# A top-k search cut into sixteen parts and laid between the dot products of an expert gather

## The chip, the cores and the metric

The kernel runs as one program on one core of a Trainium2 chip. The metric is the device time of one execution in microseconds (us). The kernel before took 3393.23 us, the median of three runs (3381.38 to 3395.39).

## What is computed

The program holds a two-layer block (mixer, attention, Fourier branch, feed-forward) and behind it a second block that ends in a PEER layer, a mixture of 16384 small experts. The change lies in that last layer alone. For 256 tokens, in two blocks of 128, and 8 heads each:

```python
qh = (hb @ w_q).reshape(tb, PEER_HEADS, 2, PEER_HALF)
s1 = jnp.einsum('thd,nd->thn', qh[:, :, 0], keys1)      # 128 scores of the first half
s2 = jnp.einsum('thd,nd->thn', qh[:, :, 1], keys2)      # 128 scores of the second half
v1, i1 = lax.top_k(s1, PEER_TOPK)                       # 16 best of each half
v2, i2 = lax.top_k(s2, PEER_TOPK)
cand = (v1[..., :, None] + v2[..., None, :]).reshape(tb, PEER_HEADS, kk)
best, pos = lax.top_k(cand, PEER_TOPK)                  # 16 best of the 256 pairs
eidx = jnp.take_along_axis(cidx, pos, axis=-1)          # their expert numbers
gates = jax.nn.softmax(best.astype(jnp.float32), axis=-1)
act = jax.nn.gelu(jnp.einsum('td,thkd->thk', hb, u_tab[eidx]), approximate=False)
return jnp.einsum('thk,thkd->td', gates * act, v_tab[eidx])
```

So each token has 8 x 16 = 128 experts, each with a row of 1024 numbers in `u_tab` and one in `v_tab`. The result goes through the residual, a last RMS norm and out.

## The kernel before, in words

**Layout.** The two expert tables are stored side by side, so one row of `experts` is 2048 numbers, 8 KB. Tokens lie on the 128 partitions. One gather (an indirect DMA that GpSimd issues, line 2696) fetches one expert for each of 128 tokens, 128 x 8 KB = 1 MB. There are 256 gathers: 16 units (a unit is one head of one token block, `u`; units 0 to 7 are the first block) with 16 experts each.

**The ring.** Fetched rows lie in a ring of 8 slots (`PEER_RING`, `R`): four in `work`, four in `weight_ring`. Expert `q*R + r` of a unit uses slot `r`; a unit has two halves, `q` = 0 and 1. For each gather:

- GpSimd waits until the matmul of eight gathers before is done (semaphore `product`), copies the expert numbers (line 2692) and issues the gather (line 2696).
- VectorE waits until the rows have landed and takes the dot product with the tokens (line 2717), into `dot`.
- ScalarE takes the Gelu (line 2786), multiplies it by the gate (2788) and spreads it over a diagonal matrix (2793).
- TensorE multiplies this diagonal by the second half of the rows, in two matmuls of 512 columns that each stand as two in the profile (line 2891), and adds up in PSUM over a whole block.

**The search.** The 16 expert numbers of unit `u + 1` are found on VectorE while unit `u` is worked on. `Search` has four steps: `halves` (the 16 best of 128, for both halves of the key, from line 2620), `pairs` (all 256 sums and their 16 best, from 2628), `numbers` (expert numbers from positions, 2637 to 2646; it ends with `ranked`, for which GpSimd waits before the next unit) and `weights` (the softmax, 2653 to 2655; its exponential is ScalarE's line 2660). The steps stand in one piece each ahead of dot products 0, 4, 8 and 12 of a unit. The order is written out by hand:

```python
for r in range(R):
    if searches(u) and r % 4 == 0:
        steps[(q * R + r) // 4]()
    dve.wait_ge(c.gathered[r], ...)
    dve.tensor_tensor_reduce(...)
```

**Gates and dots.** `gate4` and `dot` hold eight values, one half of a unit. Ahead of each half VectorE copies the eight gates (line 2712), and for that waits until ScalarE has made the last diagonal of the half before (`act_out`).

**The end of a token block.** `finish` (lines 2728 to 2735) gates the sum, adds the residual and applies the norm, in turns with ScalarE (2798, 2800). `finish(0)` stands on VectorE between unit 8's body and the loop, `finish(1)` at the very end.

**Units and the loop.** `over_units` writes units 0 to 8 out, runs units 9 to 14 in a hardware loop (`Fori`), and writes unit 15 out. Units 0 to 3 also hold the query products of four heads (`PEER_LATE`, line 2827), unit 5 the turning of the residual rows (lines 2869, 2769).

**Ahead of unit 0.** VectorE copies the first block's tokens, runs `halves` of unit 0, copies the second block's tokens (line 2740), then runs `pairs`, `numbers` and `weights`.

Of the kernel before, what the change touches and what calls it, by code (L numbers as in the profile page):

```python
# [9 lines left out]

# [7 lines left out]
ALU = mybir.AluOpType  # L18
# [3 lines left out]
P = 128  # L22
# [29 lines left out]
PEER_EARLY, PEER_LATE, PEER_ROWS_UNIT = (0, 1, 2, 7), (3, 4, 5, 6), 5  # L52
# [2486 lines left out]
def peer(c, a, out_rows):  # L2539
# [24 lines left out]
    def score_bank(n):  # L2564
# [4 lines left out]
    apart, diag, place, dot, gl, w, gate4, acc, s, v, idx, idf, cand, best, less, pos, sel, eq, ef, small = c.carve(  # L2569
        (R // 2, 2 * D), (R, P), (R,), (R,), (R,), (R,), (R,), (D,),  # L2570
        (2, PEER_N), (2, K), (2, K), (2, K), (1, K * K), (1, K), (1, K), (1, K), (2, K), (K, K), (2, K), (2,))
# [7 lines left out]

    class Search:  # L2580


        def __init__(self, dve, unit):
            self.dve, self.unit, self.n = dve, unit, 0
# [13 lines left out]
        def best16(self, table, values, places, count):  # L2598

            dve = self.dve  # L2600
            for r in range(2):
                part = slice(8 * r, 8 * r + 8)
                for i in range(count):
                    done = self.mark(dve.max(out=values[:, i, part], in_=table[:, i, :]))  # L2604
                self.wait(done)
                for i in range(count):
                    done = self.mark(dve.max_index(out=places[:, i, part], in_max=values[:, i, part], in_values=table[:, i, :]))  # L2607
                self.wait(done)
                if r == 0:
                    for i in range(count):  # L2610
                        done = self.mark(dve.match_replace(out=table[:, i, :], in_to_replace=values[:, i, part],
                                                           in_values=table[:, i, :], imm_value=LOWEST))
                    self.wait(done)
# [11 lines left out]
        def pairs(self):  # L2625

            dve = self.dve
            self(dve.tensor_tensor(cand.rearrange("p h (x y) -> p (h x) y", y=K), v[:, 0, :].unsqueeze(2).to_broadcast([P, K, K]),
                                   v[:, 1, :].unsqueeze(1).to_broadcast([P, K, K]), ALU.add))
            self.best16(cand, best, pos, 1)  # L2630
# [3 lines left out]
        def numbers(self):  # L2634

            dve = self.dve
            self(dve.tensor_scalar(sel_u[:, 0], pos[:, 0, :], 4, None, ALU.logical_shift_right))
            self(dve.tensor_scalar(sel_u[:, 1], pos[:, 0, :], K - 1, None, ALU.bitwise_and))
            self(dve.tensor_copy(ef, sel_u))
            for r in range(2):  # L2640
                self(dve.tensor_tensor(eq, ef[:, r].unsqueeze(2).to_broadcast([P, K, K]),  # L2641
                                       c.constant("iota").unsqueeze(1).to_broadcast([P, K, K]), ALU.is_equal))
                self(dve.tensor_tensor(eq, eq, idf[:, r, :].unsqueeze(1).to_broadcast([P, K, K]), ALU.mult))  # L2643
                self(dve.tensor_reduce(sel[:, r], eq, AX.X, ALU.add))  # L2644
            self(dve.tensor_scalar(sel[:, 0], sel[:, 0], float(PEER_N), None, ALU.mult))
            self(dve.tensor_tensor(experts_u[:, bass.ds(self.unit * K, K)], sel[:, 0], sel[:, 1], ALU.add))
            dve.sem_inc(c.ranked, 1)  # L2647

        def weights(self, head):
# [6 lines left out]
                                   ALU.mult))  # L2656

# [8 lines left out]
    with c.stage() as block:  # L2666
        def searches(unit):
            return not (isinstance(unit, int) and unit == 2 * H - 1)

        def over_units(engine, body, between=None):  # L2670
# [3 lines left out]
            if between:  # L2674
                between()
            with engine.Fori(0, H - 2) as j:
                body(j + (H + 1), 1)
            body(2 * H - 1, 1)
# [25 lines left out]
        def _(dve):  # L2704
            def body(u, t):
                if searches(u):
                    search = Search(dve, u + 1)
                    steps = (search.halves, search.pairs, search.numbers, lambda: search.weights(u + 2))
                for q in range(G):
                    if q or not (isinstance(u, int) and u == 0):  # L2710
                        dve.wait_ge(c.act_out, u * K + q * R)
                    dve.tensor_copy(gate4, gates[:, bass.ds(u * K + q * R, R)]).then_inc(c.vec_done, 1)
                    for r in range(R):
                        if searches(u) and r % 4 == 0:
                            steps[(q * R + r) // 4]()
                        dve.wait_ge(c.gathered[r], u * (16 * G) + (16 * q + 16))
                        dve.tensor_tensor_reduce(out=urows[r], in0=urows[r], in1=tokens[:, t, :], scale=1.0,  # L2717
                                                 scalar=0.0, op0=ALU.mult, op1=ALU.add, accum_out=dot[:, r:r + 1]
                                                 ).then_inc(c.vec_out, 1)

            def finish(t):
                chain = Chain(dve, c.copied)
                chain.n = 6 * t
                dve.wait_ge(c.product, (t + 1) * H * K)
                dve.wait_ge(c.row_copied, 8)
# [342 lines left out]
```

## Time and profile before

| | before |
|---|---|
| median of three runs | 3393.23 us (3381.38 to 3395.39) |
| profiled execution | 3393.63 us |
| its span | 3391.8 us |
| work around the span | 1.8 us |
| mean granted TensorE clock | 0.968 of full |
| gathered rows | 256 x 1 MB = 268 MB |
| first gather issued, last dot product begins | 2718.59 us, 3376.87 us |

The span is the time from the first to the last instruction of the profiled execution, and all positions below are counted from its start. The engines are PE (TensorE matmul), PEld (weight load), DVE (VectorE), ACT (ScalarE), POOL (GpSimd), SP (SyncE). A row of the timeline gives start and duration in us, then engine, line and operation; "idle before" in square brackets is the time in which the engine stood still ahead of the instruction, and what released it.

### The profile page before, as it was taken

What the parts mean: (1) busy time and instruction counts of PE and PEld (TensorE: products, weight loads), DVE (VectorE), ACT (ScalarE), POOL (GpSimd) and SP (SyncE); (2) the same over time, 40 slices, a digit from 0 to 9 for tenths busy, and PEclk for the clock granted to TensorE, in tenths of its full rate; (3) what the DMA queues carried; (4) which work ended last, traced back from release to release, by engine and by line L of the source; (5) the groups of instructions that cost most, each with busy time, mean ns of one, the idle gap of its engine ahead of it and who ended that gap; (6) DMA issues with size and microseconds to landing.
All of it is one profiled execution on the core that took longest, in us unless ns stands there. A gap on an engine that the chain in (4) does not pass through costs nothing. (4 is left out here: it accounts for less than half of the span.)

```text
span 3391.8 us, 31790 instructions
## 1 busy us (share of the span) xinstructions
PE 3135.7 (92%) x11490; PEld 1976.7 (58%) x11490; DVE 1450.9 (43%) x3401; ACT 759.6 (22%) x1765; POOL 423.7 (12%) x576
## 2 busy tenths in 40 slices
PE   6999999999999999998999999989989899877787
PEld 2556555754447644476776668878878754333332
DVE  4333444354242501003223436734028277777775
ACT  2122133320001100002111331010022244434443
POOL 0000000000000000000000000000000066555664
PEclk8999999999999999999999999999998899899889
DMA  6221211254342622233222224469432399999998
GB/s 225 81 69 50 62 50 38 62 198 137 113 172 75 235 75 74 81 115 91 87 93 70 68 75 134 150 235 342 151 123 67 126 381 420 411 410 399 422 398 342
DMA packets 273404, 585.63 MB, mean 173 GB/s; under 512 B 10920, under 2 KB 230952, under 8 KB 233584
## 3 DMA queue, kind: packets, MB, share of 16 engines
q0 software_dynamic: 44592, 343.17, 25.0%
q1 hardware_dynamic: 228672, 240.58, 22.0%
q8 instruction: 90, 1.47, 0.2%
q14 instruction: 50, 0.41, 0.0%
HBM read 582.63 MB, written 1.08 MB: 172 GB/s over the span
## 5 line engine op out<-in xcount | busy, mean ns | idle before, releaser
L1500 PE MATMUL banks<-normed,weight_ring 128*128 128x256 f32 (+1 forms) x2272 | 709.8, 475 | 14.4 <-PEq L298 6.0
L1500 PEld LDWEIGHTS banks<-normed,weight_ring 128*128 128x128 f32 x2272 | 435.5, 192 | 286.6 <-issue 242.8
L754 PE MATMUL banks<-normed,weight_ring 128*128 128x512 f32 (+1 forms) x1280 | 488.1, 537 | 29.7 <-PEq L298 18.4
L1500 PE MATMUL banks<-branches,weight_ring 128*128 128x256 f32 (+1 forms) x1648 | 477.4, 451 | 0.0
L1500 PEld LDWEIGHTS banks<-branches,weight_ring 128*128 128x128 f32 x1648 | 313.1, 190 | 162.0 <-issue 133.9
L754 PEld LDWEIGHTS banks<-normed,weight_ring 128*128 128x128 f32 x1280 | 244.9, 193 | 251.7 <-issue 240.3
L2891 PE MATMUL banks<-work 128*128 128x512 f32 x512 | 273.2, 682 | 107.9 <-ACT work L2793 104.9
L763 PE MATMUL banks<-weight_ring,normed 128*128 128x256 f32 x1408 | 319.3, 383 | 4.6 <-DVE work L1244 4.6
L763 PEld LDWEIGHTS banks<-weight_ring,normed 128*128 128x128 f32 x1408 | 265.3, 191 | 58.9 <-issue 23.9
L400 DVE CUSTOM_DVE_ANT_0 work<-work 128x1024 f32<-128x1024 f32 x188 | 219.1, 1222 | 105.2 <-DMA work<-ada_turned 98.1
L2891 PEld LDWEIGHTS banks<-work 128*128 128x128 f32 x512 | 108.0, 219 | 250.6 <-issue 168.8
L2891 PE MATMUL banks<-weight_ring,work 128*128 128x512 f32 x512 | 234.4, 597 | 15.0 <-ACT work L2793 14.9
L2717 DVE CUSTOM_DVE_ANT_0 weight_ring<-weight_ring,branches 128x1024 f32<-128x1024 f32 x128 | 155.7, 1226 | 111.6 <-DMA weight_ring<-experts,work 108.7
L2891 PEld LDWEIGHTS banks<-weight_ring,work 128*128 128x128 f32 x512 | 94.8, 190 | 128.8 <-issue 89.2
L2717 DVE CUSTOM_DVE_ANT_0 work<-work,branches 128x1024 f32<-128x1024 f32 x128 | 151.7, 1224 | 22.8 <-DMA work<-experts,work 17.4
L2696 POOL DMA_INDIRECT work<-experts,work x128 | 144.5, 1129 | 108.6 <-POOL work L2692 85.1
L2696 POOL DMA_INDIRECT weight_ring<-experts,work x128 | 138.6, 1083 | 103.3 <-POOL work L2692 76.7
L1637 DVE SCALAR_TENSOR_TENSOR stream<-banks,modulation,stream 128x256 f32<-128x256 f32 x48 | 22.7, 483 | 287.9 <-PE banks L1500 287.9
L1689 DVE TENSOR_TENSOR branches<-banks,branches 128x512 f32<-128x512 f32 (+1 forms) x44 | 24.1, 558 | 261.3 <-PE banks L1500 261.3
L1270 DVE TENSOR_REDUCE work<-banks 128x2 f32<-128x1024 f32 (+1 forms) x48 | 50.2, 1046 | 200.2 <-PE banks L866 200.2
L2786 ACT ACTIVATE work<-work 128x1 f32<-128x1 f32 x256 | 51.7, 202 | 310.2 <-DVE work L2717 306.5
L2692 POOL COPY work<-branches 128x1 uint32<-128x1 uint32 (+1 forms) x256 | 106.8, 417 | 112.1 <-DVEq L2647 64.2
(434 smaller groups left out, 2911.9 us busy)
## 6 DMA issues: line engine op xcount, KB each, us to landing
weight_ring<-w_in SPq DMA_DIRECT2D x98, 1024.0 KB, 5.3
work<-ada_turned POOLq DMA_DIRECT2D x43, 1536.0 KB, 8.8
weight_ring<-w_ffn_in SPq DMA_DIRECT2D x44, 1024.0 KB, 5.2
weight_ring<-w_ffn_out SPq DMA_DIRECT2D x20, 1024.0 KB, 5.2
weight_ring<-w_out SPq DMA_DIRECT2D x12, 1024.0 KB, 5.2
weight_ring<-w_br_ml SPq DMA_DIRECT2D x8, 1024.0 KB, 5.7
weight_ring<-w_br_da SPq DMA_DIRECT2D x8, 1024.0 KB, 5.2
weight_ring<-w_br_fn SPq DMA_DIRECT2D x8, 1024.0 KB, 5.3
```

The lines of the kernel that those rows point to most:

```text
L400: last = dve.tensor_tensor_reduce(out=out, in0=slot[:, t, :], in1=self.rows[:, row, :], scale=1.0, scalar=0.0, op0=ALU.mult, op1=ALU.add, ...
L754: last = pe.matmul(proj_bank(tile)[:, since:T], w[:, kk, half * P:(half + 1) * P], c.h[:, kk, since:T], start=kk == 0, stop=kk == KT - 1)
L763: last = pe.matmul(proj_bank(tile)[:, x * CHUNK:(x + 1) * CHUNK], c.h[:, kk, j * P:(j + 1) * P], w[:, kk, :], start=kk == 0, stop=kk == KT ...
L1270: chain(dve.reduce_max(its[:, 6:8], c.psum[:, u:u + 2, 0:keys(i)], AX.X))
L1500: ins = pe.matmul(bank(i)[:, in_bank(p0, p1)], w[:, k - at, half * P:(half + 1) * P], source[:, k, cols(p0, p1)], start=k == 0, stop=k == ...
L1637: dve.scalar_tensor_tensor(out, bank(i + t)[:, in_bank(p, p + 1)], mod[:, gate_tile + t, parts[p][2]:parts[p][2] + 1], out, ALU.mult, ALU. ...
L1689: dve.tensor_tensor(out, bank(B_UP + NF + j)[:, in_bank(0, wide)], out, ALU.mult).then_inc(c.drained, 1)
L2692: pool.tensor_copy(place_u[:, r:r + 1], experts_u[:, bass.ds(u * K + (q * R + r), 1)]).then_inc(c.pool_done, 1)
L2696: pool.indirect_dma_start(out=fetched[r], out_offset=None, in_=a["experts"], in_offset=bass.IndirectOffsetOnAxis(ap=place_u[:, r:r + 1], a ...
L2717: dve.tensor_tensor_reduce(out=urows[r], in0=urows[r], in1=tokens[:, t, :], scale=1.0, scalar=0.0, op0=ALU.mult, op1=ALU.add, accum_out=do ...
L2786: act.activation(gl[:, r:r + 1], dot[:, r:r + 1], ACT.Gelu).then_inc(c.act_done, 1)
L2891: last = pe.matmul(c.banks[2 * t + half][:], diag[:, r, :], vrows[r][:, half * 512:(half + 1) * 512], start=first, stop=isinstance(u, int) ...
```

## The change

- `Search` is cut finer. `halves` now takes in the pairs up to the striking out of the eight best, in eight parts; `numbers` starts with the second eight and has six parts, `weights` is the seventh. A part stands ahead of each dot product.
- The search of a unit starts earlier: `halves` of unit `u + 2` runs in the second half of unit `u`, `numbers` and `weights` of unit `u + 1` in the first half of unit `u`. Before the first unit, the search of unit 0 runs whole, then the second tokens are copied, then `weights` of unit 0 and `halves` of unit 1.
- The exponential on ScalarE moves from expert 8 to expert 4 of a unit.
- `dot` and the gates (`gate_pair`) have 16 places, two sets of eight. VectorE, before it copies eight gates, waits for the half before the last one and not for the last one.
- `finish(0)` is gone as one piece; its steps (`ending(0)`) stand in unit 8 ahead of dot products 3, 5, 7, 12 and 15, and ScalarE's two steps at experts 9 and 14. Its small sums have places of their own. `finish(1)` stays at the end as it was.
- The heads whose query weights are loaded ahead are 0 to 3, before 0, 1, 2 and 7.
- The loop has five units (9 to 13), before six; units 14 and 15 are written out.

```diff
-PEER_EARLY, PEER_LATE, PEER_ROWS_UNIT = (0, 1, 2, 7), (3, 4, 5, 6), 5
+PEER_EARLY, PEER_LATE, PEER_ROWS_UNIT = (0, 1, 2, 3), (4, 5, 6, 7), 5
...
         def halves(self):
             if isinstance(self.unit, int) and self.unit < H:
                 self.dve.wait_ge(c.score_copied, turn_of(self.unit) + 1)
             self.dve.sem_clear(c.searched)
+            self.n = 0
             self(self.dve.tensor_copy(s.rearrange("p i n -> p (i n)"),
                                       scores[:, bass.ds(self.unit * (2 * PEER_N), 2 * PEER_N)]))
-            self.best16(s, v, idx, 2)
+            self.largest(s, v, 0, 2)
+            yield
+            self.locate(s, v, idx, 0, 2)
+            yield
+            self.strike(s, v, 2)
+            yield
+            self.largest(s, v, 1, 2)
+            yield
+            self.locate(s, v, idx, 1, 2)
             self(self.dve.tensor_copy(idf, idx))
...
+            yield
+            self(self.dve.tensor_tensor(cand.rearrange("p h (x y) -> p (h x) y", y=K), ..., ALU.add))
+            self.largest(cand, best, 0, 1)
+            yield
+            self.locate(cand, best, pos, 0, 1)
+            yield
+            self.strike(cand, best, 1)
+            yield
+
+        def numbers(self):
...
+            self.largest(cand, best, 1, 1)
+            yield
+            self.locate(cand, best, pos, 1, 1)
             self(dve.tensor_tensor(less[:, 0, :], best[:, 0, :], best[:, 0, 0:1].to_broadcast([P, K]), ALU.subtract))
             dve.sem_inc(c.shifted, 1)
...
             for r in range(2):
                 self(dve.tensor_tensor(eq, ef[:, r]..., ALU.is_equal))
                 self(dve.tensor_tensor(eq, eq, idf[:, r, :]..., ALU.mult))
+                if r == 0:
+                    yield
                 self(dve.tensor_reduce(sel[:, r], eq, AX.X, ALU.add))
+            yield
...
-            with engine.Fori(0, H - 2) as j:
+            with engine.Fori(0, H - 3) as j:
                 body(j + (H + 1), 1)
-            body(2 * H - 1, 1)
+            for u in (2 * H - 2, 2 * H - 1):
+                body(u, 1)
...
             def body(u, t):
-                if searches(u):
+                parts = [iter(())] * 2
+                if searches(u + 1):
                     search = Search(dve, u + 1)
-                    steps = (search.halves, search.pairs, search.numbers, lambda: search.weights(u + 2))
+                    parts[0] = chain(search.numbers(), search.weights(u + 2))
+                if searches(u + 2):
+                    parts[1] = Search(dve, u + 2).halves()
+                ends = ending(0) if isinstance(u, int) and u == H else {}
                 for q in range(G):
-                    if q or not (isinstance(u, int) and u == 0):
-                        dve.wait_ge(c.act_out, u * K + q * R)
-                    dve.tensor_copy(gate4, gates[:, bass.ds(u * K + q * R, R)]).then_inc(c.vec_done, 1)
+                    if not (isinstance(u, int) and u == 0):
+                        dve.wait_ge(c.act_out, u * K + (q * R - R))
+                    dve.tensor_copy(gate_pair[:, q * R:(q + 1) * R], gates[:, bass.ds(u * K + q * R, R)]).then_inc(c.vec_done, 1)
                     for r in range(R):
-                        if searches(u) and r % 4 == 0:
-                            steps[(q * R + r) // 4]()
+                        next(parts[q], None)
+                        if q * R + r in ends:
+                            ends[q * R + r]()
                         dve.wait_ge(c.gathered[r], u * (16 * G) + (16 * q + 16))
...
+                return {3: first, 5: lambda: gated(1), 7: added, 12: averaged, 15: scaled}
...
             copy_tokens(0)
             search = Search(dve, 0)
-            search.halves()
+            for _ in search.halves():
+                pass
+            assert search.n == IN_HALVES
+            for _ in search.numbers():
+                pass
             copy_tokens(1)
-            search.pairs()
-            search.numbers()
-            search.weights(1)
+            for _ in chain(search.weights(1), Search(dve, 1).halves()):
+                pass
...
                     for r in range(R):
                         at = q * R + r
+                        if at == 4 and searches(u + 1):
+                            exponentials(act, u + 2)
+                        if isinstance(u, int) and u == H and at in (9, 14):
+                            (square if at == 9 else root)(0)
```

## Rows read from the trace of the kernel before

**Rows 1.** The page's slices of the span: what the DMA engines moved.

```profile
GB/s 225 81 69 50 62 50 38 62 198 137 113 172 75 235 75 74 81 115 91 87 93 70 68 75 134 150 235 342 151 123 67 126 381 420 411 410 399 422 398 342
```

**Rows 2.** Busy time by stretch: engines, then granted clock, DMA share, GB/s.

```profile
2724.00:3376.00 652.00, 530.10 (x1239) 238.47 (x1237) 467.73 (x1176) 290.30 (x839) 386.14 (x505) 0.93 1.00 411
3130.00:3230.00 100.00, 78.08 (x154) 32.58 (x155) 76.19 (x198) 45.18 (x129) 63.70 (x80) 0.88 1.01 422
...
2960.00:2980.00 20.00, 18.73 (x43) 7.84 (x41) 15.37 (x44) 6.68 (x22) 12.73 (x18) 0.98 0.95 369
3000.00:3020.00 20.00, 17.15 (x40) 7.16 (x39) 14.09 (x40) 6.30 (x21) 10.94 (x17) 1.00 0.99 390
3100.00:3120.00 20.00, 16.85 (x33) 7.12 (x33) 17.71 (x43) 10.90 (x30) 8.59 (x12) 0.81 0.88 338
3230.00:3250.00 20.00, 16.72 (x32) 6.87 (x32) 13.47 (x31) 10.14 (x28) 13.56 (x17) 0.83 1.00 397
3270.00:3300.00 30.00, 24.80 (x53) 9.99 (x51) 17.34 (x42) 13.58 (x36) 18.05 (x23) 0.94 0.95 371
```

**Rows 3.** Waits of POOL from 2717 us on: total, times, longest.

```profile
POOL work L2692 <- PE banks L2891: 46.2, 28, 6.9
...
POOL work L2696 <- issue: 9.9, 5, 3.4
```

**Rows 4.** Waits of DVE from 2717 us on.

```profile
DVE weight_ring L2717 <- DMA weight_ring<-experts,work: 108.7, 96, 2.2
DVE work L2712 <- ACT work L2793: 33.9, 30, 2.7
```

**Rows 5.** DVE's timeline around finish(0), and around one numbers step.

```profile
3087.31 1.23 DVE L2717 CUSTOM_DVE_ANT_0 weight_ring<-weight_ring,branches 128x1024 f32<-128x1024 f32 x1 [1.26 <-DMA weight_ring<-experts,work]
...
3095.69 0.30 DVE L2620 COPY work<-branches 128x256 f32 x1
...
3099.39 1.23 DVE L2717 CUSTOM_DVE_ANT_0 work<-work,branches 128x1024 f32<-128x1024 f32 x1 [0.18 <-DVE work L2623]
...
3275.23 0.17 DVE L2637 TENSOR_SCALAR work<-work 128x16 uint32<-128x16 uint32 x1
...
3279.39 1.22 DVE L2717 CUSTOM_DVE_ANT_0 work<-work,branches 128x1024 f32<-128x1024 f32 x1 [0.27 <-DVE branches L2646]
```

**Rows 6.** PE's and POOL's timelines behind finish(0).

```profile
3101.84 9.95 PE L2891 MATMUL banks<-work 128*128 128x512 f32 x16 [9.09 <-ACT work L2793]
...
3119.97 7.13 PE L2891 MATMUL banks<-work 128*128 128x512 f32 x16 [1.31 <-ACT work L2793]
...
3105.78 0.18 POOL L2692 COPY work<-branches 128x1 uint32 x1 [6.90 <-PE banks L2891]
```

**Rows 7.** POOL's timeline, the gather with the longest issue wait but one.

```profile
3278.41 0.97 POOL L2696 DMA_INDIRECT work<-experts,work  x1 [3.37 <-issue]
```

**Rows 8.** DMA issues: 1 MB loads of the page, then gathers from 3300 to 3378 us.

```profile
weight_ring<-w_ffn_in SPq DMA_DIRECT2D x44, 1024.0 KB, 5.2
...
weight_ring<-experts,work POOLq DMA_INDIRECT x16, 10.4
```

**Rows 9.** DVE's timeline at the end: the last dot product, the first step behind it.

```profile
3376.87 1.22 DVE L2717 CUSTOM_DVE_ANT_0 weight_ring<-weight_ring,branches 128x1024 f32<-128x1024 f32 x1 [1.24 <-DMA weight_ring<-experts,work]
...
3381.17 1.29 DVE L2728 TENSOR_TENSOR work<-banks,branches 128x512 f32<-128x512 f32 x2 [3.08 <-PE banks L2891]
```

**Rows 10.** POOL and DVE in unit 15, which has no search.

```profile
3344.70 0.72 POOL L2692 COPY work<-branches 128x1 uint32<-128x1 uint32 x1
...
3344.15 1.22 DVE L2717 CUSTOM_DVE_ANT_0 work<-work,branches 128x1024 f32<-128x1024 f32 x1 [1.25 <-DMA work<-experts,work]
```

**Rows 11.** DVE's timeline at the stage's start.

```profile
2709.03 1.29 DVE L2740 COPY branches<-banks 128x512 f32<-128x512 f32 x2
...
2722.47 0.17 DVE L2653 TENSOR_REDUCE work<-work 128x1 f32<-128x16 f32 x1 [5.19 <-ACT work L2660]
...
2726.93 1.23 DVE L2717 CUSTOM_DVE_ANT_0 work<-work,branches 128x1024 f32<-128x1024 f32 x1
```

More of the change, by code:

```diff
@@ L2596, in __call__, with largest, locate, strike @@
             self.wait()
[L2598 to L2613, printed above, removed]
+        def largest(self, table, values, r, count):
+            for i in range(count):
+                done = self.mark(self.dve.max(out=values[:, i, 8 * r:8 * r + 8], in_=table[:, i, :]))
+            self.wait(done)
+        def locate(self, table, values, places, r, count):
+            part = slice(8 * r, 8 * r + 8)
+            for i in range(count):
+                done = self.mark(self.dve.max_index(out=places[:, i, part], in_max=values[:, i, part], in_values=table[:, i, :]))
+            self.wait(done)
+        def strike(self, table, values, count):
+            for i in range(count):
+                done = self.mark(self.dve.match_replace(out=table[:, i, :], in_to_replace=values[:, i, 0:8], in_values=table[:, i, :],
+                                                        imm_value=LOWEST))
+            self.wait(done)
         def halves(self):
@@ L2667, in searches, with over_units @@
         def searches(unit):
-            return not (isinstance(unit, int) and unit == 2 * H - 1)
-        def over_units(engine, body, between=None):
+            return not (isinstance(unit, int) and unit >= 2 * H)
+        def over_units(engine, body):
             for u in range(H):
@@ L2719, in body @@
                                                  ).then_inc(c.vec_out, 1)
[L2721 to L2725, printed above, removed]
-                for half in range(2):
-                    part = slice(half * 512, (half + 1) * 512)
-                    chain.mark(dve.tensor_tensor(acc[:, part], c.banks[2 * t + half][:], gate_row[:, part], ALU.mult))
-                chain.wait()
-                chain(dve.tensor_tensor(xt[:, t, :], xt[:, t, :], acc, ALU.add))
-                dve.wait_ge(c.squared, 2 * t + 1)
-                chain(dve.tensor_scalar(small[:, 0:1], small[:, 0:1], 1.0 / D, EPS, ALU.mult, ALU.add))
-                chain(dve.reciprocal(small[:, 1:2], small[:, 0:1]))
-                dve.wait_ge(c.squared, 2 * t + 2)
-                chain(dve.scalar_tensor_tensor(tokens[:, t, :], xt[:, t, :], small[:, 0:1], gain_row, ALU.mult, ALU.mult))
+                    assert next(parts[q], None) is None
@@ new lines, in ending, with gated, first, added @@
+            def ending(t):
+                steps = Chain(dve, c.copied)
+                steps.n = 6 * t
+                def gated(half):
+                    part = slice(half * 512, (half + 1) * 512)
+                    steps.mark(dve.tensor_tensor(acc[:, part], c.banks[2 * t + half][:], gate_row[:, part], ALU.mult))
+                def first():
+                    dve.wait_ge(c.product, (t + 1) * H * K)
+                    dve.wait_ge(c.row_copied, 8)
+                    gated(0)
+                def added():
+                    steps.wait()
+                    steps(dve.tensor_tensor(xt[:, t, :], xt[:, t, :], acc, ALU.add))
+                def averaged():
+                    dve.wait_ge(c.squared, 2 * t + 1)
+                    steps(dve.tensor_scalar(mean, mean, 1.0 / D, EPS, ALU.mult, ALU.add))
+                    steps(dve.reciprocal(inverse, mean))
+                def scaled():
+                    dve.wait_ge(c.squared, 2 * t + 2)
+                    steps(dve.scalar_tensor_tensor(tokens[:, t, :], xt[:, t, :], mean, gain_row, ALU.mult, ALU.mult))
+                return {3: first, 5: lambda: gated(1), 7: added, 12: averaged, 15: scaled}
@@ L2794, in body, with square, root @@
                                        ).then_inc(c.act_out, 1)
-            def finish(t):
+            def square(t):
                 act.wait_ge(c.copied, 6 * t + 3)
-                act.activation(acc, xt[:, t, :], ACT.Square, accum_out=small[:, 0:1]).then_inc(c.squared, 1)
+                act.activation(acc, xt[:, t, :], ACT.Square, accum_out=mean).then_inc(c.squared, 1)
+            def root(t):
                 act.wait_ge(c.copied, 6 * t + 5)
-                act.activation(small[:, 0:1], small[:, 1:2], ACT.Sqrt).then_inc(c.squared, 1)
+                act.activation(mean, inverse, ACT.Sqrt).then_inc(c.squared, 1)
             copy_query(0)
@@ L2810, in _ @@
             copy_scores(3)
-            over_units(act, body, lambda: finish(0))
-            finish(1)
+            over_units(act, body)
+            square(1)
+            root(1)
         @block.tensor
```

38 lines of the change are left out of this document (19 added, 19 removed).

## The prediction

> **What bounds the kernel now.** I read the page's slices first. The expert stage is the last 8 of 40 slices, and there the DMA engines move about 400 GB/s and more, far above all that comes earlier [rows 1]. Then the busy times by stretch. In an undisturbed stretch of 100 us the core moves 422 GB/s with a DMA share of 1.01, and 421 is what many other stretches show, while DVE is busy for 76 of 100 us, POOL for 64, ACT for 45 [rows 2]. So the stage is bound by the gathers: one takes 1.0486 MB / 421 GB/s = 2.49 us, and 16 of them, a unit, 39.8 us. No engine's work per unit is that long. DVE waits for landed rows in nearly every stretch, 108.7 us in one ring half alone [rows 4], which says the same from its side.
>
> What can be won is then only the time in which the DMA engines have nothing to fetch. From 2724 to 3376 us the mean is 411 GB/s [rows 2]. 652 us x 411 / 421 = 636.5 us would do, so 15.5 us are lost, 0.46% of the run. Five stretches hold most of it, by (421 - rate) / 421 x length: 2960 to 2980 us 2.5 us, 3000 to 3020 us 1.5, 3100 to 3120 us 3.9, 3230 to 3250 us 1.1, 3270 to 3300 us 3.6 [rows 2]. That is 12.6 us; the other 2.9 us are thinly spread.
>
> **Why the queue runs dry.** The waits of POOL name it: it waits 28 times, 46.2 us in all and at most 6.9 us, for the matmul that frees a slot [rows 3]. The clearest case is `finish(0)`. A dot product starts at 3087.31 us, the next at 3099.39 us, as the ending and then the `halves` step (from 3095.69 us) stand between [rows 5]. For 12 us nothing leaves the ring, which holds 8 x 2.49 = 19.9 us of fetching. PE, which stood still for 9.1 us, then comes back at half clock: 16 matmuls take 9.95 us where the same 16 take 7.13 us at 3119.97 us [rows 6], and the granted clock of 3100 to 3120 us is 0.81 [rows 2]. POOL gets its slot at 3105.78 us [rows 6].
>
> The smaller dips have two parts. One is a block of search: the `numbers` step begins at 3275.23 us and the dot product behind it at 3279.39 us, 4.2 us [rows 5], behind a wait for ScalarE that costs 33.9 us over 30 times, 1.1 us each [rows 4]. The other is a wait of POOL for nothing the profile shows, 3.37 us at 3278 us, where the loop ends [rows 7]; the usual one is 0.8 us, so 2.6 us too much.
>
> How much lateness does a full ring bear? From landing to a free slot at least 4.3 us pass: the last dot product starts at 3376.87 us and the matmul behind it is done at 3381.17 us [rows 9]. POOL's copy, wait and gather add 0.18 + 0.8 + 0.97 = 2.0 us [rows 6, 7]. That leaves 19.9 - 6.3 = 13.6 us from issue to landing. A 1 MB load from the other queue needs 5.2 us [rows 8], my bound for the least. So a full ring bears 8.4 us. In the last unit the measured time is 10.4 us [rows 8], so it bore only 5.2 us there. Blocks of 4 us plus 1 us of wait plus 2.6 us on POOL plus a cold PE go beyond that; single ones don't.
>
> **The change part by part.**
>
> *Sixteen parts.* Instructions and bytes stay the same; nothing is computed twice. DVE's load per unit stays at about 0.76 x 39.8 = 30 us. The longest part is reduce, compare, multiply, reduce, 4 x 0.43 + gaps, an estimate of 1.8 us from the 4.2 us of the whole step [rows 5], which has six such instructions and six short ones. With the dot product of 1.23 us it makes 3.0 us against 2.49 us between landings: 0.5 us late, taken back at the next part. So no block over 2 us is left. The two dips without a code wait or ending that I count to the blocks alone, 2960 and 3230 us, are 3.6 us; I take 3 us back. Below, the bound is 0, if they come from something else.
>
> *Two sets.* The 33.9 us of DVE waits go [rows 4]. DVE isn't the bound, so this by itself gives nothing; it removes about 1 us of lateness ahead of each block, which I count as part of the above. If DVE had no cover (it has 24 us in 100), it would be worth 2.1 us per unit.
>
> *The ending of block 0.* `finish(0)` (7.2 us, from the end of the dot product at 3088.54 us to the start of `halves` [rows 5]) is cut up over 12 dot products. Its steps are 0.7 us to 1.3 us; DVE must wait for ScalarE's square and root, which in the new order run at experts 9 and 14 and cost ScalarE table loads. What is queued behind these waits is the next dot product and, behind ScalarE, the diagonals; I allow 3 us of lateness, inside the 8.4 us. The 3.9 us dip goes, and with it the cold PE. The store of the first 0.5 MB, 1.2 us of DMA time at 421 GB/s, stays.
>
> *Code waits.* The waits on POOL stay, one at the end of the loop, now a unit earlier. With a fuller ring 2.6 us lies inside the 8.4 us, and even inside the 5.2 us. The dips at 3000 and 3270 us are 5.1 us; I take back 3.5 us and leave 1.6, as a part of POOL's backlog may never be made up (see the rivals).
>
> *The thin rest* of 2.9 us: I take 0.8 us.
>
> *The start.* The tokens' second copy, 1.29 us in the way of the search of unit 0 [rows 11], moves behind it, so the first gather starts 1.2 us earlier. DVE then waits, as before, for the exponential at 2722.47 us, as ScalarE's order is the same. Behind it stand `weights` and eight parts where before four and a half stood: the first dot product comes about 1.9 us later than 2726.93 us. The gathers in flight (8, at 2 us and more each on POOL, over 16 us from the first issue) don't need a slot before 2733 us, and ScalarE and PE are late there anyhow. I take 1.2 us; the bounds are 0 and 1.3.
>
> *The end*, `finish(1)`, and everything ahead of the stage is unchanged. The swapped heads load the same bytes; head 4 is searched in unit 2 and copied in unit 1, so it isn't late. More code for one unit: nothing on the bound.
>
> Sum: 3 + 3.9 + 3.5 + 0.8 + 1.2 = 12.4 us. The profiled execution took 3393.6 us (span 3391.8 and 1.8 around it), so 3393.6 - 12.4 = 3381.2 us, and this execution lies 0.4 us above the median. I say 3381 us, -0.36%. What the measurement can tell from no change is about 0.5%, 17 us.
>
> **The rivals.**
>
> *A, nearly all comes back.* 15.5 - 1.2 (the store) + 1.2 = 15.5 us: 3378 us. For it speaks that unit 15, which has dot products alone, shows no dip. It is the floor of this mechanism; beyond 0.5% only the measurement's own spread can bring it. Chance 0.2.
>
> *B, the dips stay.* If the dips at 2960, 3000, 3230 and 3270 us hang on POOL's own delays and not on blocks, only `finish(0)` and the start are won: 3.9 + 1.2 = 5.1 us, 3388 us. For it: one dip of two has a long code wait beside it [rows 7]. Against: at 3105.78 us POOL plainly waits for PE. Chance 0.2.
>
> *C, slower: POOL is locked to the dot products.* A copy that takes 0.18 us when free [rows 6] takes 0.72 us at 3344.70 us, and it ends when the dot product that began at 3344.15 us does [rows 10]. So DVE holds POOL up. In unit 15 POOL needs 0.72 + 0.8 + 0.97 = 2.49 us per gather, exactly DMA's pace. Today POOL catches up at 2.0 us during the search blocks, when no dot product runs. With parts between all dot products there is no such time. If the parts hold it up as well, POOL becomes the bound: each 0.1 us over 2.49 costs 256 x 0.1 = 26 us in all. It decides from 2.54 us on, where it eats the 12.4 us. With 2.6 us the net would be 28 - 12.4 = 16 us slower, 3409 us. Against it: in unit 15 the lock let go at just the pace of DMA, and from 3130 to 3230 us, with search, POOL is busy for 0.637 x 2.49 = 1.59 us per gather [rows 2], less than the 0.72 + 0.97 = 1.69 us there. Chance 0.08.
> The Trainium skill, GPSIMD Engine Reference, Specifications, states that GpSimd shares its SBUF interfaces with VectorE and contends with instructions that read two SBUF inputs. The stretched copy beside a dot product of two inputs agrees. By that rule the compare, multiply and add instructions of the search would hold POOL up too, so it speaks for this rival; by its absence the sum above stands.
>
> *My forecast* has 0.52.
>
> **How the numbers follow.** Likeliest 3381 us. A ends at 3378, with the measurement's spread 3375; B at 3388 and up to 3393 with both small terms missing. C is left out above. Range 3374 to 3393. Faster by over 0.5% (under 3376.3 us) needs A and a little more: 0.13. Slower by over 0.5% (above 3410 us) is the stronger half of C: 0.05. Within: 0.82.
>
> **What would show it.** Right: no stretch of 20 us in the stage but the start and the end under 415 GB/s; POOL's waits for PE many and short, none over 3 us; DVE's wait for ScalarE ahead of the gate copy gone; PE's clock at full from 2730 us on; the last dot product 11 to 13 us earlier. Wrong: POOL's cycle above 2.49 us with no wait for PE (C), or a dip at the loop's end as deep as before (B). The prediction fails if POOL's backlog, once lost, isn't made up, or if a dip appears in unit 8, where ending, table loads and search meet.

## The result, and the profile after

The changed kernel took 3398.59 us (median of 20 runs, 3388.43 to 3412.56), the kernel before 3391.11 us in the runs beside it (20 runs, 3381.29 to 3401.45). The ratio is 1.0026, 95% interval 1.0014 to 1.0038. So it is slower by 0.26%, some 7 to 9 us, where 12 us of gain were forecast, and the time lies above the forecast's range. Against the bound of 0.5% for no change it is still "within", but the sign is clear.

The profiled execution took 3396.22 us, its span is 3394.4 us. Spans hide part of the loss here: the stages ahead of the expert stage end earlier or later by up to 17 us from one profile to the next, in kernels that are the same up to there. So I measure the stage by itself, from the start of the first gather to the start of the last dot product. Before: 3376.87 - 2718.59 = 658.3 us. After, POOL's first gather:

```profile
2710.34 1.02 POOL L2720 DMA_INDIRECT work<-experts,work  x1 [0.90 <-POOL work L2716]
```

and on DVE's timeline the first and the last dot product:

```profile
2722.20 1.28 DVE L2746 CUSTOM_DVE_ANT_0 work<-work,branches 128x1024 f32<-128x1024 f32 x1
...
3379.48 1.23 DVE L2746 CUSTOM_DVE_ANT_0 weight_ring<-weight_ring,branches 128x1024 f32<-128x1024 f32 x1 [1.25 <-DMA weight_ring<-experts,work]
```

3379.48 - 2710.34 = 669.1 us, 10.9 us longer. There is one profile of each kernel, so how far this length varies from run to run isn't known. (Lines: 2720 is the gather, 2716 POOL's copy, 2746 the dot product; before they were 2696, 2692 and 2717.)

The slices of the page, granted TensorE clock and GB/s:

```profile
PEclk8999999999999999999999999999999999999999
...
GB/s 225 81 69 50 62 50 38 62 198 137 114 171 75 235 75 76 79 115 96 83 93 75 63 75 134 155 238 335 149 127 64 140 396 418 408 402 411 401 401 326
```

The clock is at full in nearly the whole stage, as forecast: 0.99 from 2730 to 3376 us, where the kernel before had 0.93 [rows 2]. Against [rows 1] the rates are lower in five of the eight slices. The busy times by stretch of 20 us, in the columns of [rows 2], show where:

```profile
2740.00:2760.00 20.00, 20.00 (x58) 10.71 (x57) 12.27 (x33) 6.69 (x22) 13.46 (x16) 1.00 1.00 395
2760.00:2780.00 20.00, 17.78 (x53) 8.82 (x52) 14.78 (x37) 10.77 (x29) 13.95 (x16) 1.00 0.99 390
...
3000.00:3020.00 20.00, 13.61 (x28) 4.46 (x27) 13.11 (x32) 8.90 (x24) 12.23 (x14) 1.00 0.95 367
...
3100.00:3120.00 20.00, 15.66 (x34) 5.50 (x32) 14.56 (x43) 9.91 (x27) 14.34 (x16) 1.00 1.01 421
...
3200.00:3220.00 20.00, 14.50 (x30) 5.13 (x31) 13.02 (x34) 6.29 (x21) 13.62 (x15) 1.00 0.99 378
3220.00:3240.00 20.00, 14.85 (x32) 5.11 (x30) 13.88 (x37) 9.07 (x25) 13.59 (x17) 1.00 0.97 387
```

The deep dip of 3100 to 3120 us (338 GB/s in [rows 2]) is gone. In its place come shallow ones over the whole stage, one right behind the start. DVE is busy for 12 to 15 of 20 us in them: it isn't the bound. The groups of the page say what is (busy time, mean ns of one, idle time before):

```profile
L2720 POOL DMA_INDIRECT work<-experts,work x128 | 158.4, 1238 | 108.9 <-POOL work L2716 81.9
L2720 POOL DMA_INDIRECT weight_ring<-experts,work x128 | 147.5, 1153 | 103.2 <-POOL work L2716 74.3
L2716 POOL COPY work<-branches 128x1 uint32<-128x1 uint32 (+1 forms) x256 | 136.9, 535 | 69.1 <-DVEq L2670 63.3
```

POOL's time per gather is (158.4 + 147.5 + 136.9 + 108.9 + 103.2) / 256 = 2.56 us, above the 2.49 us that DMA needs. The same sum before is 2.35 us. 256 x 2.56 us fill nearly the whole of the 658.8 us from the start of the first gather to that of the last (3369.11 us); before, 46 us of that time were waits for slots. A gather's copy took 417 ns before and takes 535 ns now, with the same number of instructions. POOL's waits confirm that it is the bound; it hardly waits for a slot any more ([rows 3]: 28 times, 46.2 us):

```profile
POOL work L2720 <- POOL work L2716: 79.4, 99, 0.9
...
POOL work L2716 <- PE banks L2943: 4.1, 1, 4.1
```

(A slot is waited for ahead of the copy, L2716. Ahead of the gather, L2720, POOL waits only for its own copy, usually 0.8 us, even where a row names PE as the releaser.)

And a gather now lands a median of 8.1 us after its issue (10.4 us in [rows 8]): the ring's slots stand ready, and POOL is late to fill them.

```profile
weight_ring<-experts,work POOLq DMA_INDIRECT x128, 8.1
```

How it comes about stands in the two timelines of the second dip, POOL first, then DVE:

```profile
3207.21 0.73 POOL L2716 COPY work<-branches 128x1 uint32 x1
3208.74 0.97 POOL L2720 DMA_INDIRECT work<-experts,work  x1 [0.80 <-PE banks L2943]
3209.71 1.11 POOL L2716 COPY work<-branches 128x1 uint32 x1
3211.62 0.96 POOL L2720 DMA_INDIRECT work<-experts,work  x1 [0.79 <-PE banks L2943]
```

```profile
3206.67 1.23 DVE L2746 CUSTOM_DVE_ANT_0 weight_ring<-weight_ring,branches 128x1024 f32<-128x1024 f32 x1 [0.47 <-DMA weight_ring<-experts,work]
...
3209.55 1.23 DVE L2746 CUSTOM_DVE_ANT_0 weight_ring<-weight_ring,branches 128x1024 f32<-128x1024 f32 x1 [1.24 <-DMA weight_ring<-experts,work]
```

The first copy is stretched from 0.2 to 0.73 us and ends at 3207.94 us, where the dot product that began at 3206.67 us ends (3207.90 us); the second ends at 3210.82 us, behind the one that ends at 3210.78 us.

The later POOL gets, the worse it can become. At 3002.09 us a gather begins behind a wait of 3.38 us for which the profile shows no cause. The next four begin 2.47, 2.45, 2.67 and 3.04 us later, each counted from the one before, so POOL doesn't catch up but falls further behind. Ahead of the last of them stands a copy that began together with a dot product and lasted as long as it, here on POOL and on DVE:

```profile
3010.66 1.26 POOL L2716 COPY work<-branches 128x1 uint32<-128x1 uint32 x1
```

```profile
3010.65 1.23 DVE L2746 CUSTOM_DVE_ANT_0 work<-work,branches 128x1024 f32<-128x1024 f32 x1 [1.29 <-DMA work<-experts,work]
```

Such a round takes 1.26 + 0.80 + 0.97 = 3.0 us, where a free one takes 2.0.

### The profile page after: what moved, and what is told of

Read it like the earlier page. It is cut to its first block and busy times, and to the rows that moved or that the text cites. A ratio compares the mean times of both kernels' runs of the same rounds, so it can differ in the third digit from the quotient of the medians.

```text
span 3394.4 us, 31818 instructions
## 1 busy us (share of the span) xinstructions
PE 3130.3 (92%) x11490; PEld 1943.6 (57%) x11490; DVE 1438.1 (42%) x3401; ACT 753.3 (22%) x1760; POOL 476.6 (14%) x576
## 5 line engine op out<-in xcount | busy, mean ns | idle before, releaser
L2943 PE MATMUL banks<-work 128*128 128x512 f32 x512 | 254.7, 621 | 63.8 <-ACT work L2842 58.5
L2943 PE MATMUL banks<-weight_ring,work 128*128 128x512 f32 x512 | 250.2, 617 | 64.3 <-ACT work L2842 63.3
L401 DVE CUSTOM_DVE_ANT_0 work<-work 128x1024 f32<-128x1024 f32 x188 | 219.1, 1221 | 103.4 <-DMA work<-ada_turned 96.3
L2943 PEld LDWEIGHTS banks<-work 128*128 128x128 f32 x512 | 88.5, 191 | 211.2 <-ACT work L2842 128.6
L2720 POOL DMA_INDIRECT work<-experts,work x128 | 158.4, 1238 | 108.9 <-POOL work L2716 81.9
L2720 POOL DMA_INDIRECT weight_ring<-experts,work x128 | 147.5, 1153 | 103.2 <-POOL work L2716 74.3
L2716 POOL COPY work<-branches 128x1 uint32<-128x1 uint32 (+1 forms) x256 | 136.9, 535 | 69.1 <-DVEq L2670 63.3
```

Of the source, the lines that this page charges most:

```text
L401: last = dve.tensor_tensor_reduce(out=out, in0=slot[:, t, :], in1=self.rows[:, row, :], scale=1.0, scalar=0.0, op0=ALU.mult, op1=ALU.add, ...
L2716: pool.tensor_copy(place_u[:, r:r + 1], experts_u[:, bass.ds(u * K + (q * R + r), 1)]).then_inc(c.pool_done, 1)
L2720: pool.indirect_dma_start(out=fetched[r], out_offset=None, in_=a["experts"], in_offset=bass.IndirectOffsetOnAxis(ap=place_u[:, r:r + 1], a ...
L2943: last = pe.matmul(c.banks[2 * t + half][:], diag[:, r, :], vrows[r][:, half * 512:(half + 1) * 512], start=first, stop=isinstance(u, int) ...
```

## The experiments

All but the changed kernel (20 runs) are timed against the kernel before in five rounds, 12 runs each (b_pairs 6, sp_psum 10). "POOL per gather" is the sum of above, "stage" is first gather to last dot product in the one profiled execution.

| kernel | median us | ratio to before (95%) | POOL per gather | stage us |
|---|---|---|---|---|
| before | 3391.1 to 3393.2 | 1 | 2.35 | 658.3 |
| changed kernel | 3398.6 | 1.0026 (1.0014 to 1.0038) | 2.56 | 669.1 |
| a_single | 3383.7 | 0.9972 (0.9958 to 0.9987) | 1.99 | 648.5 |
| b_single | 3387.1 | 0.9986 (0.9973 to 1.0000) | 2.00 | 650.6 |
| a_groups | 3385.9 | 0.9984 (0.9970 to 0.9998) | 2.38 | 652.9 |
| a_start | 3393.7 | 1.0009 (0.9996 to 1.0022) | 2.55 | 663.6 |
| a_pairs | 3386.4 | 0.9992 (0.9977 to 1.0006) | 1.96 | 654.3 |
| b_pairs | 3400.2 | 1.0038 (1.0023 to 1.0052) | 1.92 | 669.0 |
| a_start_pairs | 3384.5 | 0.9981 (0.9969 to 0.9994) | 1.96 | 651.3 |
| gsp | 3382.8 | 0.9981 (0.9968 to 0.9994) | 2.04 | 650.5 |
| a_psum | 3386.8 | 0.9988 (0.9975 to 1.0000) | 2.24 | 654.6 |
| sp_psum | 3383.7 | 0.9968 (0.9953 to 0.9984) | 1.79 | 651.0 |
| b_ending | 3389.3 | 0.9992 (0.9979 to 1.0006) | 2.38 | 657.0 |
| b_sets | 3387.4 | 0.9992 (0.9978 to 1.0006) | 2.41 | 652.8 |

Theory L: VectorE's dot products hold GpSimd up, and, evenly spread, leave it no time to catch up, so that it becomes the bound. Rival S: the later first dot product costs the time.

**a_single and b_single: the same spacing, one operand less.** Both leave the tokens out of the dot product, so their output is not the reference's. The sum also doesn't write its 1024 products back, which the dot product does; a_psum below keeps that write.

```diff
-dve.tensor_tensor_reduce(out=urows[r], in0=urows[r], in1=tokens[:, t, :], ..., accum_out=dot[...])
+dve.tensor_reduce(dot[...], urows[r], AX.X, ALU.add)
```

> The changed kernel, but each dot product is replaced by a sum over the gathered row (tensor_reduce over 1024 numbers), which reads one operand from SBUF where the dot product reads two; the output is therefore not the reference's. Theory L (lock): GpSimd is held up by VectorE's two-input instructions; in the changed kernel these stand evenly spread, GpSimd needs 2.5 to 2.6 us per gather and becomes the bound. Then here its copy takes 0.2 us and its gather 1.0 us nearly always, POOL's busy time falls from 477 to about 300 us, and the time falls to 3375 to 3383 us, 8 to 16 us below the kernel before. Rival S (start): the changed kernel loses its time because the first dot product comes 3.6 us later behind the first issue, and GpSimd's length doesn't matter: POOL's busy time may fall, but the time stays at 3393 to 3400 us.

> The kernel before with the same replacement of the dot product by a one-input sum (output not the reference's). Theory L: GpSimd is held up here too, but catches up in the search blocks, so less is to be won: POOL's busy time from 424 to about 300 us, time 3382 to 3390 us, the dip behind the ending of the first block (3100 to 3120 us) stays, and the spread version with the same sum is 4 to 10 us faster than this one. Rival S: both replacements leave the order between the two kernels as it is, the spread one 3 to 8 us slower.

POOL's groups of a_single:

```profile
L2720 POOL DMA_INDIRECT weight_ring<-experts,work x128 | 125.2, 979 | 103.2 <-POOL work L2716 87.0
L2720 POOL DMA_INDIRECT work<-experts,work x128 | 124.2, 971 | 108.9 <-POOL work L2716 97.1
...
L2716 POOL COPY work<-branches 128x1 uint32<-128x1 uint32 (+1 forms) x256 | 49.0, 191 | 188.6 <-PE banks L2942 122.7 <-DVEq L2670 63.2 <-issue 1.4
```

One of its sums on DVE, and on POOL's timeline the copy that runs beside it:

```profile
3190.79 1.22 DVE L2746 TENSOR_REDUCE work<-work 128x1 f32<-128x1024 f32 x1 [0.74 <-DMA work<-experts,work]
```

```profile
3191.06 0.20 POOL L2716 COPY work<-branches 128x1 uint32 x1
```

The sum is as long as the dot product (1.22 us), so DVE's load and the order of its work are the same. But the copy beside it takes 0.20 us, the mean copy 191 ns in place of 535 (2 of 256 copies take over 0.3 us, where 151 did), and POOL is back to waiting for slots (122.7 us). The DMA engines then run through the stretch that held the dips:

```profile
2960.00:3300.00 340.00, 265.76 (x541) 92.81 (x540) 245.95 (x513) 150.94 (x440) 157.79 (x271) 0.99 1.01 421
```

In the changed kernel this stretch is at 403 GB/s. The time falls by 0.54% of before against the changed kernel, 18 us by the ratios (1.0026 to 0.9972), to 3383.7 us, just above what L expected; S is refuted as the whole cause. POOL's busy time of 332 us is more than the 300 us expected. With GpSimd out of the way the changed order is no longer slower than the old one: 0.9972 against 0.9986, with intervals that overlap. The medians differ by 3.5 us and the stages by 2.1 us, less than the 4 us or more that was expected. And b_single, with the blocks of search left as they were, has a stage 7.6 us shorter than the kernel before (6 us by the medians): about half of the 15.5 us that the dips cost there went back to GpSimd being held up.

**a_groups: the same parts, in groups.** (They are fifteen: eight in the second half of a unit, six and one in the first, whose last dot product has none ahead of it.)

```diff
-next(parts[q], None)
+for _ in range(({0: 4, 4: 2, 6: 1, 7: 1}, {0: 4, 4: 4})[q].get(r, 0)):
+    next(parts[q], None)
```

> The changed kernel with the same sixteen parts, but given in groups: in the first half of a unit four parts ahead of dot product 0, two ahead of 4, one ahead of 6; in the second half four ahead of 0 and four ahead of 4. Start, two sets, ending and loop stay as in the changed kernel. Theory L: blocks of search without dot products give GpSimd time to catch up; POOL's busy time falls from 477 to 430 us or less, DMA dips get fewer, and the time falls to 3384 to 3392 us. Rival S: no change, 3396 to 3400 us. Rival E (even spread helps, as predicted, and something else costs): slower than the changed kernel, above 3400 us.

The groups of POOL's copies:

```profile
L2716 POOL COPY work<-branches 128x1 uint32<-128x1 uint32 (+1 forms) x256 | 98.4, 384 | 96.0 <-DVEq L2670 63.0 <-PE banks L2944 30.8
```

and the long stretch:

```profile
2960.00:3300.00 340.00, 264.50 (x544) 100.55 (x542) 253.20 (x647) 147.64 (x435) 208.52 (x271) 0.96 1.01 418
```

The mean copy falls from 535 to 384 ns and POOL's busy time to 430.7 us, the rate is 418 GB/s, and the time is 3385.9 us: 0.42% under the changed kernel, and its interval against the kernel before ends just under 1. So the spacing, the one thing undone here, is what turned a small gain into a loss. Two sets, ending, start and loop are all kept.

**a_start: the first search between the first dot products.**

```diff
+if isinstance(u, int) and u == 0:
+    parts[0] = chain(Search(dve, 1).halves(), parts[0])   # two parts ahead of each of the first eight
...
-for _ in chain(search.weights(1), Search(dve, 1).halves()):
+for _ in search.weights(1):
```

> The changed kernel with its first search of unit 1 not ahead of the first dot product but between the first eight, two parts each. Rival S: the whole loss comes from the late first dot product, so this brings 6 to 10 us, time 3388 to 3392 us, and the stretches of 20 us behind the start are back at 420 GB/s. Theory L: the start is a part of it only; 2 to 5 us faster, 3393 to 3397 us, dips in the later units stay, POOL's busy time stays above 465 us.

Right behind the start the rate is whole again:

```profile
2740.00:2760.00 20.00, 20.00 (x58) 10.66 (x57) 13.56 (x38) 7.19 (x24) 12.74 (x18) 1.00 1.01 419
2760.00:2780.00 20.00, 18.58 (x57) 9.79 (x56) 14.89 (x40) 10.93 (x29) 14.34 (x16) 1.00 1.01 421
```

1.0026 becomes 1.0009, some 6 us by the ratios and 5.5 us by the stage; the medians say 5 us. The slow part of POOL stays (2.55 us per gather), and from 2780 to 2860 us four stretches of 20 us follow at 390 to 403 GB/s. All three measures say that the start is a part of the loss, but the two intervals overlap, so its size is rough and it isn't shown beyond doubt.

**a_pairs and b_pairs: POOL copies the numbers of two gathers at once.**

```diff
-pool.wait_ge(c.product, u * K + (q * R + r + 1 - R))
...
-pool.tensor_copy(place_u[:, r:r + 1], experts_u[:, bass.ds(u * K + (q * R + r), 1)])
+if r % 2 == 0:
+    pool.wait_ge(c.product, u * K + (q * R + r + 2 - R))
...
+    pool.tensor_copy(place_u[:, r:r + 2], experts_u[:, bass.ds(u * K + (q * R + r), 2)])
```

> The changed kernel, its dot products as they are, but GpSimd copies the expert numbers of two gathers at once and so makes 128 copies where it made 256; the first of two gathers waits for the slot of the second too. Theory L (GpSimd, held up by VectorE's dot products, is the bound of the changed kernel): its work per gather falls from 2.5 to 2.6 us by 0.5 to 0.9 us, the DMA engines run at 421 GB/s nearly throughout and the time falls to 3378 to 3386 us, below the kernel before. Rival R (the ring's depth counts for more): the later issue of each first gather costs 2.5 us of lateness, no gain, 3395 us or more. Rival S (late start): 3393 to 3398 us.

> The kernel before with the same copies for two gathers at once. Theory L: GpSimd catches up faster behind blocks, but the dips that the blocks and the ending make stay: 3383 to 3390 us, 3 to 8 us behind the changed kernel with the same edit, so that the order of the two is turned round. Rival R: 3393 us or more, as a ring with one slot less bears the blocks worse.

The changed kernel gains what it had lost (0.9992, POOL at 1.96 us per gather), just past the upper end of the 3378 to 3386 us expected. The expectation for the kernel before fell: it gets slower, 1.0038, though POOL needs only 1.92 us. Its wait for slots:

```profile
POOL work L2693 <- PE banks L2892: 165.6, 62, 10.5
```

Up to 10.5 us for one slot, where before it was 6.9 us [rows 3]. From 3000 to 3020 us the rate is 358 GB/s, before 390. My reading is that waiting for the second slot of a pair takes lateness away from the ring, and the blocks of search use it up; that agrees with the time forecast for rival R, 3393 us or more, but isn't tested apart. The order of the two kernels is turned round. As they differ in more than the spacing, this alone doesn't show that even spacing is good once POOL has time to spare.

**a_start_pairs and gsp: both, and both in groups.** (gsp takes the groups of a_groups from unit 0's second half on.)

> The changed kernel with copies for two gathers at once and with the first search between the first dot products. If both effects are apart, 2 to 5 us below the changed kernel with pairs alone: 3374 to 3383 us. If the late start costs only because GpSimd can't catch up afterwards, no more than 1 us below it.

> The same as the last one, but with the parts of the search in groups of four. Theory L: once GpSimd has time to spare, even spacing should be as good as or better than groups: 0 to 4 us slower than the last one. If blocks help even then, it is faster.

0.9981 both; against a_pairs (0.9992) the start brings 0.11%, which the intervals don't separate from nothing. At 3384.5 us a_start_pairs misses the 3374 to 3383 us expected. Groups or not makes no difference that the runs can tell: once POOL has time to spare the spacing matters little either way. The stages are 3.1 and 3.9 us shorter than a_pairs'.

**a_psum and sp_psum: the tokens in PSUM.** This keeps the reference's result.

```diff
+if u == 6 and q == 0 and r < 4:
+    dve.tensor_copy(c.banks[4 + r][:], tokens[:, r // 2, (r % 2) * 512:(r % 2 + 1) * 512])
...
-in0=urows[r], in1=tokens[:, t, :]
+in0=urows[r], in1=psum banks 4 + 2 * t and 5 + 2 * t        # from unit 7 on
```

> The changed kernel; in unit 6 the normed tokens are copied to four free PSUM banks, and from unit 7 on the dot product reads them there, so that it has one operand in SBUF and one in PSUM. Theory L in its narrow form (what holds GpSimd up is the dot product's second read from SBUF): from unit 7 on GpSimd's copy takes 0.2 us and its gather 1.0 us nearly always, the stretches behind 3040 us are at 420 GB/s, POOL's busy time falls from 477 to about 400 us, and the time falls by 5 to 9 us to 3390 to 3394 us. If any long VectorE instruction holds GpSimd up, whatever its operands, nothing changes: 3396 to 3400 us. If the dot product gets slower by over 0.3 us through PSUM, that shows in its own row.

> The version with copies for two gathers, the first search between the first dot products, and the tokens in PSUM from unit 7 on. Theory L: DMA at 421 GB/s throughout, 0 to 4 us below the same version without PSUM, 3378 to 3384 us; no more is to be had in this stage, as its floor is 637 us of fetching.

From 3060 to 3370 us POOL's copies stand so in the changed kernel:

```profile
L2716 POOL COPY work<-branches 128x1 uint32 (+1 forms) x119 | 71.6, 602 | 0.8
```

and so in a_psum, with the dot product of its DVE beside it:

```profile
L2716 POOL COPY work<-branches 128x1 uint32 (+1 forms) x117 | 22.8, 195 | 60.1 <-PE banks L2952 59.5 <-issue 0.4
```

```profile
L2755 DVE CUSTOM_DVE_ANT_0 weight_ring<-weight_ring,banks 128x1024 f32<-128x1024 f32 x64 | 78.2, 1221 | 43.9 <-DMA weight_ring<-experts,work 43.4
```

It is the same instruction, no slower (1221 ns), with one of its two operands read from PSUM: 602 ns become 195 ns. So neither the length of DVE's instruction nor DVE's load nor its write holds POOL up, but the second read from SBUF. The time, 3386.8 us, is 0.38% under the changed kernel, more than the 5 to 9 us expected. sp_psum has the lowest ratio of all, 0.9968, below the kernel before beyond doubt, but not apart from a_start_pairs; 3383.7 us lies in the range expected.

**b_ending and b_sets: the other parts alone, on the kernel before.** b_ending has the diff's `ending(0)` with ScalarE's steps at experts 9 and 14, b_sets `gate_pair`, the 16 places of `dot` and the earlier wait.

> The kernel before with only the ending of the first block laid between the dot products of unit 8. As predicted for that part: the dip of 3100 to 3120 us goes, 3 to 4 us are won, 3387 to 3390 us. If the time only moves elsewhere in unit 8 (table loads, waits for ScalarE): 3391 to 3395 us.

> The kernel before with only the two sets of gates and dots. As predicted for that part: DVE's 33.9 us of waits for ScalarE go, and each block begins 1 us earlier; 0 to 3 us won, 3388 to 3391 us. Theory L: no more than that, POOL's busy time stays at 420 to 435 us.

Both come out at 0.9992 with an interval over 1, 2 and 4 us by the medians. Neither is shown to gain, and neither is shown to lose. POOL's busy time in b_sets is 439 us, above the 420 to 435 us expected. b_ending's stretches:

```profile
3080.00:3100.00 20.00, 17.14 (x38) 7.01 (x37) 13.10 (x35) 9.47 (x25) 12.70 (x16) 0.97 1.00 392
3100.00:3120.00 20.00, 12.06 (x26) 4.64 (x25) 15.84 (x39) 9.09 (x25) 13.17 (x17) 0.96 1.01 420
3120.00:3140.00 20.00, 15.93 (x34) 6.76 (x34) 14.32 (x39) 7.59 (x26) 11.42 (x15) 0.93 1.00 409
```

The dip of 3.9 us becomes (29 + 1 + 12) / 421 x 20 = 2.0 us. The whole stage is 1.3 us shorter than before.

## Why the prediction was wrong, point by point

*The bound of the kernel before* was read rightly: the gathers at 421 GB/s, and nothing to win but the dips. a_single shows the floor of it: 648.5 us of stage, 9.8 us under before, where the sum without the second token copy's 1.2 us was 11.2 us. But 7.6 of these 9.8 us come in b_single too, without the change. So what the sum put down to blocks of search hung in good part on GpSimd, which rival B came nearer to saying.

*The step that failed* is leaving rival C out of the sum, with a chance of 0.08. Its mechanism was stated and is what happened: POOL is held up by the dot products, catches up only in blocks without them, and even spacing takes the blocks away. Its turning point, 2.54 us per gather, was passed with 2.56 us, and with that its own formula gives 3399 us (18 us lost, 12.4 us won); that this fits so well is in part luck, as the 12.4 us didn't all come. One condition of it wasn't needed, that the parts of the search hold POOL up as well: the dot products do it alone. The reason against it, that POOL was busy for only 1.59 us per gather from 3130 to 3230 us, took a mean over blocks and bunches of dot products for the rate under even spacing; the right row was unit 15, the one unit with spread dot products, where POOL needed 2.49 us, all of DMA's pace and nothing over. I took this for "just enough". But an engine with no slack can't make up a wait of 3.4 us on POOL or a late dot product, and behind the wait at 3002 us it even fell further back, with rounds of up to 3.0 us. POOL's backlog isn't made up, the very case in which the prediction says that it fails.

The Trainium skill, GPSIMD Engine Reference, Specifications, states that GpSimd shares its SBUF interfaces with VectorE, and contends with instructions that have two SBUF inputs. The runs agree in both directions (copies of 535 ns with two SBUF operands, 191 ns with one; 602 and 195 ns with the second in PSUM). The search's own compare and multiply instructions have two as well, yet with them alone left, in a_single, the mean copy is 191 ns and the longest 0.37 us. They are 0.42 us long, and what they add is small.

*The lateness that the ring bears* was added up wrongly in one place: 13.6 - 10.4 is 3.2 us, and not the 5.2 us given for the last unit. The 2.6 us of a wait on POOL fit into that with hardly anything left.

*The start* was mis-sized. I took 1.2 us of gain with 0 as the lower bound. The gathers did start 1.2 us earlier (11.9 us behind the search's first copy, before 13.1 us), but the first dot product comes 2722.20 - 2710.34 = 11.9 us behind the first gather, before 8.3 us. a_start puts the cost at about 5 us. The cover I named (POOL needs no slot before 16 us) fell short: POOL was ready for its ninth gather 15.0 us after the first began, and the slot came free 4.1 us later, the one wait for a slot above.

*The parts* were right in shape: no block over 2 us, clock nearly at full, DVE's waits for ScalarE ahead of the gates gone. POOL's waits for slots, forecast as many and none over 3 us, are down to one of 4.1 us, as it is late itself. What the parts are worth by themselves isn't shown. With GpSimd free the whole change, parts, ending, sets and the costly start together, is worth 2.1 us of stage (a_single against b_single), where the sum had 3 + 3.5 us for the parts alone.

*The ending* was right in direction: the stretch of 3100 to 3120 us is at 421 GB/s. Alone it takes 1.9 us of the 3.9 out of the dip, by the one profile of b_ending; its time (0.9992, interval over 1) doesn't tell this from nothing.

*Two sets* at nothing by itself: 0.9992, in keeping with that, though by the stage of one profile (652.8 us, 5.5 us under before) it may be more; this stays open.

*The range* ended at 3393 us and held no case of C, whose small form, 2.56 us, costs 256 x 0.07 = 18 us against DMA's pace; against before the medians differ by 7.5 us.

## What to carry to other kernels

Before evening out an engine's work, ask which other engine lives on its lumps. Here GpSimd was at full speed only while VectorE ran no dot product with both operands in SBUF, and the lumps of search, ugly as they were for the ring, were its time to catch up. Look for the stretch of the old trace that already has the new spacing and ask whether the feeding engine has slack there, not only whether it keeps up. And when GpSimd issues the gathers that bound a stage, give VectorE's long instructions one operand from PSUM, or make GpSimd's steps fewer; the second pays only if no slot of the ring is given up for it that blocks of other work need, as b_pairs got slower.

## What the runs showed of the hardware that was not expected

- From 3060 to 3370 us a dot product whose second operand is in PSUM takes 1221 ns (a_psum), with both in SBUF 1228 ns (changed kernel), and leaves GpSimd's copy at 195 ns instead of 602 ns.
- GpSimd's gather instruction is held up as well, not only its copy: 0.97 us free, up to 2.0 us in the changed kernel, mean 1238 ns against 971 ns in a_single. 104 of 256 gathers take over 1.1 us there, 2 in a_single.
- POOL's wait of 3.4 us for nothing that the profile shows stands in a_single too, at the loop's end (3261 us, one unit earlier than before), and costs nothing there: the stretch around it is at 421 GB/s. POOL waits for a slot ahead of the copies in front of it, so the ring is full.
